# A two-block transformer kernel in float32 halves: the wide and narrow products of neighbouring units are put in mirrored order

## The chip, the cores and the metric

The kernel runs on one core of one Trainium2 chip. The metric is the device time of one execution in microseconds (us): the median of the timed runs. Traces come from one further execution under the hardware profiler. Engines are named as in the profile: PE is TensorE's matmuls, PEld its weight loads, DVE is VectorE, ACT is ScalarE, POOL is GpSimd, SP the engine that issues most of the transfers.

## The reference

256 tokens of width 1024 go through two blocks, each of depth one, all in float32. Cut to what matters here:

```python
# first block
h = rmsnorm(x) @ w_in                    # 1024 -> 6216: recurrence, attention, indexer, two gates
merged = sigmoid(gate_a) * ya + sigmoid(gate_b) * yb
x = x + merged @ w_out
up = rmsnorm(x) @ w_up                   # 1024 -> 2 * 3072
x = x + (gelu(conv(up[:, :3072])) * up[:, 3072:]) @ w_down
x = x + sigmoid(rmsnorm(x) @ w_ple_gate) * (p @ w_ple_proj)
# second block
gate, up = split(rmsnorm(x) @ ffn1_w_in) # 1024 -> 2 * 2816
x = x + 0.5 * (silu(gate) * up) @ ffn1_w_out
proj = rmsnorm(x) @ w_mix_in             # two attentions and their gates
merged = g_a * (y_a @ w_branch_a) + g_b * (y_b @ w_branch_b)
x = x + merged @ w_o
x = x + 0.5 * swiglu(rmsnorm(x))         # again 2 * 2816
return rmsnorm(x)
```

## The kernel before

Every float32 matrix product is made of three products of rounded parts. A weight `w` is split into `wh` (ACT rounds it, `round_unit`, L686) and `wl` (DVE subtracts, `rest_unit`, L1364). The activations are split the same way, and the high and the low part of a tile lie side by side. So a **wide** product has 512 columns: a 128x128 block of `wh` against the high and low part together. A **narrow** one has 256 columns: a block of `wl` against the high part. A weight block takes one wide and one narrow product.

The weights come in **units**, in the order of their use (200 in all), through a ring of three slots. A unit is mostly 1024x256 weights, that is 16 blocks, two halves (`s`) of eight (`k`). For each unit the chain is: a transfer into `raw`, ACT's rounding, DVE's subtraction, the unit's products on PE, which raise `mm_done`, and then the readers of its PSUM bank. The semaphore `rest` counts units whose `wl` is there, and PE waits for it at a unit's start (`unit_ready`). `read_d` and `read_a` count the banks that DVE and ACT have read.

Each engine's program is written out by hand, so the order of the work is that of the code. Four places matter here.

- `both_halves` (L2023) does one unit: 16 wide products, then 16 narrow. The up projections `UP1` (24 units, first block), `UP2` and `UP3` (22 each) are such units in `ffn_up`, nearly all of them in a loop of three units per pass. Unit `r` waits for `rest` of its own weights and for the reader of unit `r - 3`. In `UP1` DVE does for each unit: `add_halves` (L1787, which adds the two halves of the bank and frees it), two scalings (L1799), the product of the unit before (L1826), two taps of a convolution (L1816), and the subtraction for unit `r + 3` (L1364).
- `GB` is the gate of the attention branch in the first block: four units (L2485, L2488). A unit has two halves with a PSUM bank each, and each half is eight wide products, then eight narrow. The second half waits for its bank: ACT's tanh of the group before (L924, L925) in the first unit, DVE's sum of the bank (L1678) of the half three earlier in the later ones.
- `gate_unit` (L2651) does twelve units of the second block's projection in the same way (L2663, L2666). They stand between pieces of attention. The second half waits for `half_added`, which counts DVE's sums of a half's bank (L1934): half `h` needs the sum of half `h - 3`.
- `ffn_down` does the down projections `DN1` and `DN2`: eight chunks of 128 outputs, each from three pieces `r` of eight or seven blocks. In seven chunks a piece is its wide products (L2612), then its narrow ones (L2615).

The waits of the second halves, as they are written:

```python
if h < 3:
    pe.wait_ge(read_a, READ_BY["A"][group(U["QA"]) + 3 + h + 1])
elif h in (9, 10):
    pe.wait_ge(read_a, READ_BY["A"][group(U["QA"]) + h + 1 + 1])
else:
    pe.wait_ge(half_added, 8 if h == 8 else h - 2)
```

## Time and profile before

| | us |
|---|---|
| median of 3 timed runs | 1040.97 |
| lowest and highest | 1040.64, 1041.13 |
| the profiled execution: its span, first to last instruction | 1038.5 |
| PE busy | 1030.8 |
| PEld busy | 929.1 |
| DVE busy | 787.8 |
| ACT busy | 583.8 |
| POOL busy | 180.2 |

The page gives the span as the time of the profiled execution; the timed runs take 2.5 us more, which is what lies before the first and after the last instruction. PE counts as busy from the start of a product to its modelled end, and a product's row overlaps the next one's. So the step between two products is read from their starts, not from their durations.

### The profile page before, as it was taken

Reading aid. Unit: us, or ns where it says so; the run is one execution under the profiler, and the core shown is the slowest. Engines: PE = TensorE matmul, PEld = TensorE weight load, DVE = VectorE, ACT = ScalarE, POOL = GpSimd, SP = SyncE. Lnnn points to the kernel's source line nnn. Section 1 sums busy time; section 2 is a strip of 40 time slices with the busy share of each in tenths; the row PEclk is TensorE's granted clock in tenths of the full one; section 3 lists DMA queues with packets and bytes.
Section 4 is the critical chain, followed back from the end, with each engine's and each line's share of the span. In section 5 each row is a group of like instructions: output and inputs, shape, how many; then the busy total and the mean of one; then the engine's idle time right before and its main releaser. Section 6 shows DMA issues by size and latency. Waiting matters only on the chain.

```text
span 1038.5 us, 17300 instructions
## 1 busy us (share of the span) xinstructions
PE 1030.8 (99%) x6552; PEld 929.1 (89%) x6552; DVE 787.8 (76%) x956; ACT 583.8 (56%) x803; POOL 180.2 (17%) x200
## 2 busy tenths in 40 slices
PE   9999999999999999999999999999999999999997
PEld 7999998899888888899888888998889998888886
DVE  5899876958999997558888866577787688887653
ACT  5765799546656555367544544445576455554532
POOL 0300000122312221022322221010000222222200
PEclk9999999999999999999999999999999999999999
DMA  8744375756767677556767665664534557666551
GB/s 258 239 152 142 122 218 190 241 163 166 199 170 194 179 199 203 175 166 185 206 188 199 176 183 171 194 211 151 174 124 161 183 163 203 192 180 194 172 193 41
DMA packets 270751, 187.42 MB, mean 180 GB/s; under 512 B 6535, under 2 KB 259526, under 8 KB 270694
## 3 DMA queue, kind: packets, MB, share of 16 engines
q1 hardware_dynamic: 270430, 186.28, 60.1%
q8 instruction: 40, 0.66, 0.3%
q10 hardware_dynamic: 264, 0.35, 0.1%
q14 instruction: 17, 0.14, 0.0%
HBM read 185.46 MB, written 1.08 MB: 180 GB/s over the span
## 4 chain that ended last, share of the span: by engine, by line
PE 86%; DVE 9%; issue 3%; ACT 2%; DVEq 0%; ACTq 0%; POOL 0%; POOLq 0%
PE psum L2029 19%; PE psum L2067 15%; PE psum L2034 10%; PE psum L2612 6%; PE psum L2663 4%; DVE wl L1364 4%; PE psum L2615 3%; PE psum L2004 2%; PE psum L2666 2%; PE psum L2005 2%; PE psum L2006 2%; PE psum L2570 2%; PE psum L2568 2%; PE psum L2569 2%; DVE logit L1816 2%
## 5 line engine op out<-in xcount | busy, mean ns | idle before, releaser
L1364 DVE TENSOR_TENSOR wl<-raw,wh 128x2048 fp32r<-128x2048 f32 (+3 forms) x198 | 415.7, 2112 | 87.4 <-ACT wh L686 87.2
L686 ACT ACTIVATE wh<-raw 128x2048 fp32r<-128x2048 f32 (+3 forms) x199 | 328.5, 1667 | 46.3 <-PE psum L2570 25.0
L2029 PE MATMUL psum<-parts,wh 128*128 128x512 f32 x1226 | 294.3, 391 | 0.0
L2029 PEld LDWEIGHTS psum<-parts,wh 128*128 128x128 f32 x1226 | 224.8, 188 | 43.9 <-DVE wl L1364 0.5
L2034 PEld LDWEIGHTS psum<-parts,wl 128*128 128x128 f32 x1226 | 158.0, 191 | 6.5
L2034 PE MATMUL psum<-parts,wl 128*128 128x256 f32 x1226 | 160.0, 283 | 0.0
L2067 PE MATMUL psum<-parts,wh 128*128 128x256 f32 x864 | 157.0, 286 | 0.0
L2067 PEld LDWEIGHTS psum<-parts,wh 128*128 128x128 f32 x864 | 133.9, 192 | 1.1 <-issue 0.7
L2067 PE MATMUL psum<-parts,wl 128*128 128x256 f32 x432 | 119.6, 283 | 0.0
L1057 ACT ACTIVATE page_q<-psum 128x512 f32<-128x512 f32 x68 | 40.4, 594 | 121.5 <-PE psum L2034 121.5
L1303 POOL CAST parts<-page_g 128x256 f32 x68 | 40.7, 598 | 294.1 <-DVE page_g L1826 294.1
L2067 PEld LDWEIGHTS psum<-parts,wl 128*128 128x128 f32 x432 | 81.8, 192 | 0.0
L2612 PE MATMUL psum<-parts,wh 128*128 128x512 f32 x322 | 81.3, 393 | 0.1
L1787 DVE TENSOR_TENSOR page_x<-psum,page_q 128x512 f32<-128x512 f32 x68 | 46.7, 686 | 31.3 <-ACT page_q L1057 31.3
L2612 PEld LDWEIGHTS psum<-parts,wh 128*128 128x128 f32 x322 | 57.8, 189 | 11.0 <-POOL parts L1305 0.4
L1305 POOL TENSOR_TENSOR parts<-page_g,parts 128x256 f32 x68 | 62.4, 918 | 12.0 <-POOL parts L1303 11.8
L2004 PE MATMUL psum<-parts,wh 128*128 128x256 f32 x190 | 54.5, 287 | 0.1
L2005 PE MATMUL psum<-parts,wh 128*128 128x256 f32 x190 | 53.7, 283 | 0.0
L2006 PE MATMUL psum<-parts,wl 128*128 128x256 f32 x190 | 53.7, 283 | 0.0
L2663 PE MATMUL psum<-parts,wh 128*128 128x512 f32 x192 | 49.1, 398 | 0.0
L2615 PEld LDWEIGHTS psum<-parts,wl 128*128 128x128 f32 x322 | 44.2, 190 | 3.2
L2615 PE MATMUL psum<-parts,wl 128*128 128x256 f32 x322 | 45.2, 282 | 0.0
(288 smaller groups left out, 1377.4 us busy)
## 6 DMA issues: line engine op xcount, KB each, us to landing
raw<-in_ffn_w_in SPq DMA_DIRECT2D x88, 512.0 KB
raw<-in_w_up SPq DMA_DIRECT2D x48, 512.0 KB
raw<-in_w_in SPq DMA_DIRECT2D x23, 1024.0 KB
raw<-in_w_mix_in SPq DMA_DIRECT2D x20, 1024.0 KB
raw<-in_w_down SPq DMA_DIRECT2D x24, 512.0 KB
raw<-in_ffn_w_out SPq DMA_DIRECT2D x10, 1024.0 KB
raw<-in_ffn_w_out SPq DMA_DIRECT2D x16, 448.0 KB
raw<-in_ffn_w_out SPq DMA_DIRECT2D x10, 512.0 KB
```

What stands on the lines that cost most here:

```text
L686: act.activation(place(wh, u), place(raw, u), ACT.Copy).then_inc(rounded, 1)
L1305: pool.tensor_tensor(low, src, high.bitcast(F32), ALU.subtract).then_inc(lo_done, 1)
L1364: dve.tensor_tensor(place(wl, u), place(raw, u), place(wh, u).bitcast(F32), ALU.subtract).then_inc(rest, 1)
L2004: mm(ps, w, high, start=first, stop=False)
L2005: mm(ps, w, low, start=False, stop=False)
L2006: return mm(ps, wl[:, slot, w0:w0 + P], high, start=False, stop=last)
L2029: mm(banks[base + s], wh[:, u % RING, w:w + P], both[:, t0 + k, :, :].rearrange("p h t -> p (h t)"), start=(k == 0), stop=False)
L2034: ins = mm(banks[base + s][:, 0:T], wl[:, u % RING, w:w + P], both[:, t0 + k, 0, :], start=False, stop=(k == K - 1))
L2067: ins = mm(bank(group(u))[:, s * T:(s + 1) * T], w, (low if j == 1 else high)[:, t0 + k, :], start=(k == 0 and j == 0), stop=(k == K - 1 a ...
L2612: mm(ps, wh[:, slot(u), w0 + k * P:w0 + k * P + P], hidden[:, k0 + k, :, :].rearrange("p h t -> p (h t)"), start=(k0 + k == 0), stop=False)
L2615: ins = mm(ps[:, 0:T], wl[:, slot(u), w0 + k * P:w0 + k * P + P], hidden[:, k0 + k, 0, :], start=False, stop=(k0 + k == sum(pieces) - 1))
L2663: mm(gate_bank(h), wh[:, u % RING, k * 256 + s * P:k * 256 + s * P + P], hx[:, 16 + k, :, :].rearrange("p h t -> p (h t)"), start=(k == 0) ...
```

## The change

It reorders products on PE. No product is added or taken away, and the programs of the other engines are the same. `both_halves` is split into `wide` and `narrow`, and `mirrored` takes two units (or two halves) `u` and `v`: all wide products of `u`, then the waits of `v`, the first wide products of `v` (its first `k`), all narrow products of `u`, all narrow ones of `v`, and the other wide ones of `v`. `GB` and `gate_unit` use it for the two halves of a unit. `ffn_up` uses it for pairs of units; its loop now has six units per pass. In `ffn_down` the middle piece (`r == 1`) of a chunk does its narrow products first.

```diff
+            def mirrored(first, second, ready, both, t0):
+
+                (u, places), (v, others) = first, second
+                wide(u, places, both, t0)
+                ready()
+                wide(v, others, both, t0, (0,))
+                done = narrow(u, places, both, t0)
+                narrow(v, others, both, t0, last=False)
+                return done, wide(v, others, both, t0, range(1, K), last=True)
...
+                half_free(2 * m)
+                first, second = mirrored((u, ((0, gate_b_bank(2 * m)),)), (u, ((1, gate_b_bank(2 * m + 1)),)),
+                                         lambda: half_free(2 * m + 1), xx, 0)
+                first.then_inc(gate_b_half, 1)
+                second.then_inc(mm_done, 1)
...
-                begun, single = 3, n_hidden - 4 if name == "UP3" else n_hidden // 3 * 3
-                with pe.Fori(0, (single - begun) // 3) as i:
-                    for r in range(3):
-                        pe.wait_ge(read_d, READ_BY["D"][g0 + begun + r - 2] + 3 * i)
-                        split_pair(u0 + begun + r, RING_BASE[r], i, both)
-                for r in range(single, n_hidden):
+                begun, single = 3, n_hidden - 4 if name == "UP3" else n_hidden // 2 * 2 - 1
+
+                def ready(r, i=0):
+                    pe.wait_ge(read_d, READ_BY["D"][g0 + r - 2] + 6 * i)
+                    unit_ready(u0 + r, 2 * i)
+
+                def two(r, i=0):
+                    ready(r, i)
+                    first, second = mirrored((u0 + r, pair_places(RING_BASE[r % 3])), (u0 + r + 1, pair_places(RING_BASE[(r + 1) % 3])),
+                                             lambda: ready(r + 1, i), both, 0)
+                    first.then_inc(mm_done, 1)
+                    second.then_inc(mm_done, 1)
+                loops = (single - begun) // 6
+                with pe.Fori(0, loops) as i:
+                    for r in range(begun, begun + 6, 2):
+                        two(r, i)
+                for r in range(begun + 6 * loops, single - 1, 2):
+                    two(r)
+                for r in range(single - (single - begun) % 2, n_hidden):
                     pe.wait_ge(read_d, READ_BY["D"][g0 + r - 2])
                     split_pair(u0 + r, RING_BASE[r % 3], 0, both)
...
-                        for k in range(nk):
-                            if c == 0 and r == 2:
-                                pe.wait_ge(lo_done, lows + k0 + k + 1)
...
+                        for narrow_now in ((True, False) if r == 1 else (False, True)):
+                            for k in range(nk):
+                                if c == 0 and r == 2 and not narrow_now:
+                                    pe.wait_ge(lo_done, lows + k0 + k + 1)
...
+                h0, h1 = half_number(e, 0), half_number(e, 1)
+                half_free(h0)
+                first, second = mirrored((u, ((0, gate_bank(h0)),)), (u, ((1, gate_bank(h1)),)), lambda: half_free(h1), hx, 16)
+                first.then_inc(half_done, 1)
+                second.then_inc(mm_done, 1)
```

So there are ten pairs in `UP1` (units 3 to 22), nine in `UP2` (3 to 20) and seven in `UP3` (3 to 16); units 0 to 2 and the last ones stay as they were.

On PE, one unit in the loop of `UP1` (one row for a unit's first product with its wait, one for the rest of its wide products, one for its narrow ones) stood before as:

```order
L2058 REGISTER_ALU [waits read_d]
L2029 MATMUL psum<-parts,wh 128x512 [waits rest]
L2029 MATMUL psum<-parts,wh 128x512 x15
L2034 MATMUL psum<-parts,wl 128x256 x16
L2538 REGISTER_ALU
```

A pair of units stands there now as:

```order
L2080 REGISTER_ALU [waits read_d]
L2029 MATMUL psum<-parts,wh 128x512 [waits rest]
L2029 MATMUL psum<-parts,wh 128x512 x15
L2558 REGISTER_ALU
L2080 REGISTER_ALU [waits read_d]
L2029 MATMUL psum<-parts,wh 128x512 [waits rest]
L2029 MATMUL psum<-parts,wh 128x512
L2038 MATMUL psum<-parts,wl 128x256 x32
L2029 MATMUL psum<-parts,wh 128x512 x14
```

The second unit's waits for `read_d` and `rest` have moved ahead of the first unit's 16 narrow products.

On PE, the gate unit `e = 14` of the second block (halves 12 and 13) stood before as:

```order
L2663 MATMUL psum<-parts,wh 128x512 [waits half_added,rest]
L2663 MATMUL psum<-parts,wh 128x512 x7
L2666 MATMUL psum<-parts,wl 128x256 x8
L2663 MATMUL psum<-parts,wh 128x512 [waits half_added]
L2663 MATMUL psum<-parts,wh 128x512 x7
L2666 MATMUL psum<-parts,wl 128x256 x8
```

It stands there now as:

```order
L2029 MATMUL psum<-parts,wh 128x512 [waits half_added,rest]
L2029 MATMUL psum<-parts,wh 128x512 x7
L2029 MATMUL psum<-parts,wh 128x512 [waits half_added]
L2038 MATMUL psum<-parts,wl 128x256 x16
L2029 MATMUL psum<-parts,wh 128x512 x7
```

The second half's wait for `half_added` has moved ahead of the first half's eight narrow products; the four units of `GB` have the same form.

On PE, the first two pieces of a later chunk of `DN1` (`r = 0` and `r = 1`) stood before as:

```order
L2612 MATMUL psum<-parts,wh 128x512 [waits rest,read_d]
L2612 MATMUL psum<-parts,wh 128x512 x7
L2615 MATMUL psum<-parts,wl 128x256 x8
L2612 MATMUL psum<-parts,wh 128x512 [waits rest]
L2612 MATMUL psum<-parts,wh 128x512 x7
L2615 MATMUL psum<-parts,wl 128x256 x8
```

They stand there now as:

```order
L2650 MATMUL psum<-parts,wh 128x512 [waits rest,read_d]
L2650 MATMUL psum<-parts,wh 128x512 x7
L2647 MATMUL psum<-parts,wl 128x256 x8
L2647 MATMUL psum<-parts,wl 128x256 [waits rest]
L2647 MATMUL psum<-parts,wl 128x256 x7
L2650 MATMUL psum<-parts,wh 128x512 x8
```

The waits stay at the pieces' starts; only the kinds of product have changed places in the middle piece.

## Rows read from the trace of the kernel before

**Rows 1.** The page: span, PE's busy time, PE's granted clock in 40 slices.
```profile
span 1038.5 us, 17300 instructions
PE 1030.8 (99%) x6552; PEld 929.1 (89%) x6552; DVE 787.8 (76%) x956; ACT 583.8 (56%) x803; POOL 180.2 (17%) x200
...
PEclk9999999999999999999999999999999999999999
```

**Rows 2.** Timeline of PE, `UP1`, units 14 and 15: start, length, engine, line, count.
```profile
327.99 3.82 PE L2029 MATMUL psum<-parts,wh 128*128 128x512 f32 x16
331.64 2.08 PE L2034 MATMUL psum<-parts,wl 128*128 128x256 f32 x16
333.55 3.82 PE L2029 MATMUL psum<-parts,wh 128*128 128x512 f32 x16
```

**Rows 3.** Timeline of PE, a stretch of 512-column products alone (second block's values).
```profile
739.69 0.39 PE L2145 MATMUL psum<-wh,parts 128*128 128x512 f32 x1
...
741.73 0.39 PE L2145 MATMUL psum<-wh,parts 128*128 128x512 f32 x1
```

**Rows 4.** Timeline of DVE, `UP1`: subtractions for units 14 and 15, bank of unit 13.
```profile
324.04 2.28 DVE L1364 TENSOR_TENSOR wl<-raw,wh 128x2048 fp32r<-128x2048 f32 x1
...
329.75 2.28 DVE L1364 TENSOR_TENSOR wl<-raw,wh 128x2048 fp32r<-128x2048 f32 x1
331.95 0.68 DVE L1787 TENSOR_TENSOR page_x<-psum,page_q 128x512 f32<-128x512 f32 x1
```

**Rows 5.** Timeline of DVE, `UP1`: the subtraction for unit 22.
```profile
369.69 2.28 DVE L1364 TENSOR_TENSOR wl<-raw,wh 128x2048 fp32r<-128x2048 f32 x1
```

**Rows 6.** Timeline of PE: units 22 and 23 of `UP1` begin.
```profile
372.52 3.82 PE L2029 MATMUL psum<-parts,wh 128*128 128x512 f32 x16
...
378.09 1.09 PE L2029 MATMUL psum<-parts,wh 128*128 128x512 f32 x4
```

**Rows 7.** Timelines of DVE, PEld and PE: the fifth piece of `DN1`.
```profile
393.43 1.63 DVE L1364 TENSOR_TENSOR wl<-raw,wh 128x1024 fp32r<-128x1024 f32 x1
...
395.11 0.30 PEld L2612 LDWEIGHTS psum<-parts,wh 128*128 128x128 f32 x2 [0.33 <-DVE wl L1364]
...
395.45 0.40 PE L2612 MATMUL psum<-parts,wh 128*128 128x512 f32 x1
```

**Rows 8.** Timeline of DVE, `UP2`: the subtraction for unit 12.
```profile
541.42 2.83 DVE L1364 TENSOR_TENSOR wl<-raw,wh 128x2048 fp32r<-128x2048 f32 x1 [0.49 <-ACT wh L686]
```

**Rows 9.** Timeline of PE, `UP2`: unit 12 begins.
```profile
549.61 2.68 PE L2029 MATMUL psum<-parts,wh 128*128 128x512 f32 x11
```

**Rows 10.** Timelines of PE and DVE, gate unit `e = 14`: its first half, the sum of half 10.
```profile
758.08 2.14 PE L2663 MATMUL psum<-parts,wh 128*128 128x512 f32 x8
760.06 1.10 PE L2666 MATMUL psum<-parts,wl 128*128 128x256 f32 x8
...
760.13 0.68 DVE L1934 TENSOR_REDUCE page_g<-psum 128x256 f32<-128x512 f32 x1
```

**Rows 11.** Timeline of DVE: the attention scores after `e = 12`, which that sum stands behind.
```profile
751.44 0.69 DVE L1570 SCALAR_TENSOR_TENSOR logit<-psum,bias 128x512 f32<-128x512 f32 x1 [1.34 <-PE psum L2350]
```

**Rows 12.** Timelines of PE and DVE, gate unit `e = 8`: first narrow products, sum of half 2.
```profile
716.57 1.11 PE L2666 MATMUL psum<-parts,wl 128*128 128x256 f32 x8
...
716.35 0.69 DVE L1934 TENSOR_REDUCE page_y<-psum 128x256 f32<-128x512 f32 x1
```

**Rows 13.** The same of gate unit `e = 16`: first narrow products, sum of half 14.
```profile
773.82 1.11 PE L2666 MATMUL psum<-parts,wl 128*128 128x256 f32 x8
...
773.47 0.68 DVE L1934 TENSOR_REDUCE page_g<-psum 128x256 f32<-128x512 f32 x1
```

**Rows 14.** Timelines of PE and ACT, first unit of `GB`: first narrow products, the last tanh that its second half needs.
```profile
159.88 1.11 PE L2488 MATMUL psum<-parts,wl 128*128 128x256 f32 x8
...
159.75 0.50 ACT L925 ACTIVATE page_y<-psum,prm 128x256 f32<-128x256 f32 x1
```

**Rows 15.** DMA queues from 279 to 281 us: packets, MB, share of 16 engines' time.
```profile
q8 instruction: 1, 0.02, 3.7%
```

More of the change, by code:

```diff
@@ L2020, in split_half, with wide @@
                 return ins
-            def both_halves(u, base, both, t0=0, ks=range(K), before=None):
+            def wide(u, places, both, t0=0, ks=range(K), before=None, last=False):
                 for k in ks:
@@ L2026, in both_halves, with narrow, pair_places @@
                         before(k)
-                    for s in range(2):
+                    for s, ps in places:
                         w = k * 256 + s * P
-                        mm(banks[base + s], wh[:, u % RING, w:w + P], both[:, t0 + k, :, :].rearrange("p h t -> p (h t)"),
-                           start=(k == 0), stop=False)
+                        ins = mm(ps, wh[:, u % RING, w:w + P], both[:, t0 + k, :, :].rearrange("p h t -> p (h t)"),
+                                 start=(k == 0), stop=(last and k == K - 1))
+                return ins
+            def narrow(u, places, both, t0=0, ks=range(K), last=True):
                 for k in ks:
-                    for s in range(2):
+                    for s, ps in places:
                         w = k * 256 + s * P
-                        ins = mm(banks[base + s][:, 0:T], wl[:, u % RING, w:w + P], both[:, t0 + k, 0, :],
-                                 start=False, stop=(k == K - 1))
-                return ins
+                        ins = mm(ps[:, 0:T], wl[:, u % RING, w:w + P], both[:, t0 + k, 0, :],
+                                 start=False, stop=(last and k == K - 1))
+                return ins
+            def pair_places(base):
+                return tuple((s, banks[base + s]) for s in range(2))
+            def both_halves(u, base, both, t0=0, ks=range(K), before=None):
+                wide(u, pair_places(base), both, t0, ks, before)
+                return narrow(u, pair_places(base), both, t0, ks)
+            def mirrored(first, second, ready, both, t0):
[6 more added lines that the diff above has]
+                return done, wide(v, others, both, t0, range(1, K), last=True)
             def split_pair(u, base, i3=0, both=xx, t0=0):
@@ L2477, in _, with half_free @@
                 unit_ready(u)
-                for s in range(2):
-                    h = 2 * m + s
+                def half_free(h):
                     if h < 3:
@@ L2534, in ffn_up @@
                 split_pair(u0 + 2, RING_BASE[2], 0, both)
[L2535 to L2540 removed]
+                begun, single = 3, n_hidden - 4 if name == "UP3" else n_hidden // 2 * 2 - 1
[15 more added lines that the diff above has]
+                for r in range(single - (single - begun) % 2, n_hidden):
                     pe.wait_ge(read_d, READ_BY["D"][g0 + r - 2])
                     split_pair(u0 + r, RING_BASE[r % 3], 0, both)
[L2543 removed]
+                    if name == "UP3" and single <= r < n_hidden - 2:
                         turn_residual(r - single)
@@ L2608, in ffn_down @@
                     else:
-                        for k in range(nk):
-                            if c == 0 and r == 2:
-                                pe.wait_ge(lo_done, lows + k0 + k + 1)
-                            mm(ps, wh[:, slot(u), w0 + k * P:w0 + k * P + P],
-                               hidden[:, k0 + k, :, :].rearrange("p h t -> p (h t)"), start=(k0 + k == 0), stop=False)
-                        for k in range(nk):
-                            ins = mm(ps[:, 0:T], wl[:, slot(u), w0 + k * P:w0 + k * P + P], hidden[:, k0 + k, 0, :],
-                                     start=False, stop=(k0 + k == sum(pieces) - 1))
+                        for narrow_now in ((True, False) if r == 1 else (False, True)):
+                            for k in range(nk):
+                                if c == 0 and r == 2 and not narrow_now:
+                                    pe.wait_ge(lo_done, lows + k0 + k + 1)
+                                if narrow_now:
+                                    ins = mm(ps[:, 0:T], wl[:, slot(u), w0 + k * P:w0 + k * P + P], hidden[:, k0 + k, 0, :],
+                                             start=False, stop=(k0 + k == sum(pieces) - 1))
+                                else:
+                                    ins = mm(ps, wh[:, slot(u), w0 + k * P:w0 + k * P + P],
+                                             hidden[:, k0 + k, :, :].rearrange("p h t -> p (h t)"), start=(k0 + k == 0), stop=False)
                     ins.then_inc(mm_done, 1)
@@ L2653, in gate_unit, with half_free @@
                 unit_ready(u)
-                for s in range(2):
-                    h = half_number(e, s)
+                def half_free(h):
                     if h < 3:
```

15 lines of the change are left out of this document (removed).

## The prediction

> **What bounds the kernel now.** I read the page first: PE is busy for 1030.8 of the 1038.5 us, and its granted clock is full in all 40 slices [rows 1]. A busy PE could still be a PE that waits, so I then read starts in the timeline. In the loop of `UP1` unit 14 starts at 327.99 and unit 15 at 333.55 [rows 2]: a unit takes 5.56 us, 3.65 for 16 wide products and 1.91 for 16 narrow ones, with no hole, and the loop's jump back lies between these two units. So time can come from two things only: the step between products, and new waits of PE.
>
> **What the order of widths is worth.** In a stretch of 512-column products alone nine of them take 741.73 - 739.69 = 2.04 us, 0.2267 each [rows 3]. Sixteen would take 3.63; after narrow ones they take 3.65 [rows 2]. The narrow ones go at 1.91 / 16 = 0.12 from first to last, so the switch from wide to narrow costs nothing that two decimals show. A switch from narrow to wide therefore costs about 0.02 us; I bound it by 0 and 0.03. The change takes away one such switch per pair in the up projections (10 + 9 + 7), one per chunk in seven chunks of each down projection (14), and four in `GB`: 44 in all, 0.9 us (0 to 1.3). In the twelve gate units of the second block the switch in a unit's middle stays and attention mostly stands between units, so I count nothing there.
>
> [...]
>
> **What the waits cost.** The second unit or half of a pair now needs its bank and its weights before the first one's narrow products instead of behind them: 1.91 us earlier in the up projections, about 0.95 in `GB` and the gate units. So I looked at each of these places for how long the thing waited for had been ready. Two prices come from the one clean wait in the trace, at the fifth piece of `DN1`: DVE ends at 393.43 + 1.63 = 395.06, PE's weight load starts at 395.11, and the second product comes 395.45 - 395.11 = 0.34 after the first instead of 0.23 [rows 7]. So a wait ends 0.05 us after its releaser and costs another 0.11, because the load that is otherwise made ahead isn't. I take both; the bounds are 0 and 0.16.
>
> *`UP1`.* DVE needs 329.75 - 324.04 = 5.71 us for a unit here [rows 4] and PE 5.56 [rows 2]. DVE falls behind. The weights of unit 14 are ready at 326.32, 1.67 before its start; those of unit 15 at 332.03, 1.52 before [rows 2, 4]; those of unit 22 at 369.69 + 2.28 = 371.97, 0.55 before 372.52 [rows 5, 6]. Needed 1.91 earlier, the weights are late for every second unit of a pair from about unit 12 on. These waits don't add up, since DVE sets the pace in all of them; the last one, unit 22, decides. It starts at 371.97 + 0.05 + 0.11; then the pair still has 2 wide, 32 narrow and 14 wide products, 0.45 + 3.84 + 3.20 = 7.49, and unit 23 starts at 379.62 instead of 378.09 [rows 6]: +1.53. This holds if DVE's own times stay. The first unit of a pair ends about 0.45 later than before (two wide products of its partner), plus the delay; DVE reads unit 13's bank at 331.95, 3.96 after that unit's end [rows 2, 4], and later units later still, so there is room. At the fifth piece of `DN1` PE waited anyway: its load idled 0.33 us for DVE [rows 7], and with the slow second product this was about 0.4. PE now comes there 1.5 later and finds the weights, so 0.4 is given back, and two switches (0.04). Net +1.1 (0.9 to 1.3), with the ten pairs' switches already in it.
>
> *`UP2`, `UP3`.* No convolution here: the weights of unit 12 in `UP2` are ready at 541.42 + 2.83 = 544.25, 5.36 before 549.61 [rows 8, 9], so needing them 1.91 earlier costs nothing. If that cover went, each pair would pay as in `UP1`.
>
> *Gate units.* In unit `e = 14` the first half's wide products are done when its narrow ones start, at 760.06; there the second half's first wide product now stands. It needs DVE's sum of half 10, which ends at 760.13 + 0.68 = 760.81 [rows 10]. So PE waits 0.80 (with 0.05) and loses 0.11: 0.91. In `e = 8` it is 716.35 + 0.69 + 0.05 - 716.57 = 0.52, with 0.11 0.63 [rows 12]; in `e = 16` 773.47 + 0.68 + 0.05 - 773.82 = 0.38, 0.49 [rows 13]; `e = 18` repeats that pattern. In the other eight units the timeline shows the sum, or ACT's read, in time for the earlier need. These four do add up, if DVE's chain is dragged along by PE each time. It is: the sum of half 10 stands in DVE's queue behind the attention scores, the softmax and a subtraction of weights, and that chain begins with a row in which DVE idled 1.34 us for PE's scores [rows 11]. What is queued behind PE's wait (the narrow products, the next scores) moves by the same amount, and with it DVE's next chain. 0.63 + 0.91 + 0.49 + 0.49 = 2.5 (1.9 without the two prices).
>
> *`GB`.* The second half of its first unit needs ACT's tanh that ends at 159.75 + 0.50 = 160.25; the first half's wide products are done at 159.88 [rows 14]. So 0.37 + 0.05 + 0.11 = 0.53, less four switches, 0.08: +0.45. The later halves come with the sums just in time or earlier.
>
> *Down projections.* The pieces wait at their starts as before. Twelve more switches there and 16 in `UP2` and `UP3`: 28 x 0.02 = -0.56.
>
> **Sum.** +1.1 + 0.45 + 2.5 - 0.56 = +3.5 us. The profiled execution would go from 1038.5 to 1042.0; the timed median stood 2.5 us above that span, so I put the difference on the median: 1040.97 + 3.5 = **1044.5**. With no price for a wait's end and the largest switch it is +2.1, with no worth in a switch +4.4: 1043.1 to 1045.4 if the mechanism holds.
>
> **Rivals.**
>
> 1. *DVE's sums don't follow PE in the gate units.* Then the first wait puts PE behind for good and the next ones only top it up: 0.63, then 0.28, then none, 0.9 in place of 2.5. Sum +1.9: 1042.9, within 0.2%. For it: DVE has other work in its queue there. Against: rows 11.
>
> 2. *The waits don't bind, only the switches count.* If the second unit's weights were in time, the change would give 44 x 0.02: 1040.1. That is not slower, and it decides from the point where the weights are ready 1.91 us ahead in `UP1` and the sums 0.95 ahead in the gates. For it: that is so in `UP2` and `UP3` [rows 8, 9]. Against: 0.55 at unit 22 [rows 5, 6], and sums that end behind the new need [rows 10, 12, 13].
>
> 3. *A switch is worth nothing*: +4.4, 1045.4. For it only that one place with 3.65 against 3.63 is a small difference; against it, that it is the same in every unit I read.
>
> 4. *The longer loop.* Instructions come in blocks, one of which took 3.7% of 16 engines in 2 us, about 1.2 us [rows 15]. A pass of three units had 96 products; now it has six units and 192, each with its weight load. If a jump back finds its target gone, PE waits for a block: five jumps back (2 + 2 + 1) at up to 1.2 each, up to 6 on top of +3.5, 1045.7 to 1050.5. Against: a jump back cost nothing before [rows 2]. The Trainium skill says in "Runtime: NRT & Kernel Launch", section "Instruction fetch mechanics", that a taken branch whose target is outside the current two pages of 16 KiB forces a fetch before execution goes on, but also gives PE a memory of eight such pages; no row here shows which holds for the longer pass.
>
> **How the numbers follow.** The forecast has 0.66, rival 1 0.11, rival 2 0.06, rival 3 0.06, rival 4 0.08. The last 0.03 is for faster by over 0.2%: it takes 2.1 us, and 44 switches would have to be worth 0.05 each with no wait, more than rows 2 and 3 allow. A measurement of this kernel can tell about 0.2% from no change, 2.1 us. Slower by more: 0.66 + 0.06 + 0.08 = 0.80; within: 0.11 + 0.06 = 0.17. The range takes in the forecast with its bounds, rival 1 and rival 3, which is 0.83: 1042.4 to 1046.2, a little wider than the bounds for what a wait costs at places I haven't read.
>
> **What would show it.** In the changed kernel's trace DVE's weight subtractions in `UP1` should release PE's first wide product of units 14 to 22 (the even ones), and unit 23 should start 1.5 us later against the start of `UP1`. The wait in `DN1`'s fifth piece should be gone. DVE's sums should release the second halves in `e = 8`, 14, 16 and 18, and ACT's tanh that of the first unit of `GB`. `UP2` should be shorter by 0.2, with no wait. The forecast is wrong if PE never waits there, if the gate units' waits shrink one after the other (rival 1), or if there are holes in PE at the jumps back, once per pass (rival 4).

## The result, and the profile after

The changed kernel takes 1044.59 us (median of 5 runs, 1044.11 to 1044.78). The kernel before, run beside it, takes 1040.80 (1040.60 to 1041.13). The ratio is 1.0035, with a 95% interval of 1.0024 to 1.0046: slower by more than the 0.2% named above. Forecast were 1044.5 and a range of 1042.4 to 1046.2. In every run here that has both figures the time is 1.7 to 1.9 us above the span (1044.11 and 1042.3 in the execution below); the 2.5 given ahead sets a median beside the span of another execution.

The page of the changed kernel's profile, with the lines that answer to [rows 1]:

```profile
span 1042.3 us, 17274 instructions
...
PE 1032.7 (99%) x6552; PEld 927.7 (89%) x6552; DVE 788.4 (76%) x956; ACT 584.8 (56%) x803; POOL 177.8 (17%) x200
...
PEclk9999999999999999999999999999999999999999
```

The span grew by 3.8 us, PE's busy time only by 1.9, and the granted clock is full in every slice. PE does the same products; it waits more. I read where from the starts of PE's rows. The table gives the time from the first product of one unit to the first product of a later one, so what happens ahead of a stage doesn't enter. The columns e1 to e13 are experiments of the next section.

| stage (us) | before | change | e1 | e2 | e3 | e4 | e5 | e13 |
|---|---|---|---|---|---|---|---|---|
| `GB` and the branch products, to the output product | 67.08 | 67.51 | 67.55 | 67.55 | 67.08 | 67.58 | 67.08 | 67.08 |
| `UP1`, unit 0 to unit 23 | 129.63 | 131.23 | 131.17 | 129.62 | 129.62 | 131.18 | 129.62 | 129.45 |
| unit 23 and `DN1` | 73.26 | 72.70 | 72.70 | 73.22 | 73.17 | 72.87 | 73.28 | 72.70 |
| `UP2`, unit 3 to its end | 105.77 | 105.59 | 105.59 | 105.59 | 105.59 | 105.77 | 105.59 | 105.59 |
| `DN2` | 61.98 | 61.87 | 61.85 | 61.85 | 61.85 | 61.99 | 61.86 | 61.87 |
| gate units `e = 6` to 18, to the product ahead of 19 | 89.06 | 91.68 | 89.06 | 91.66 | 89.06 | 91.59 | 90.00 | 89.06 |
| `UP3`, unit 3 to its last unit | 101.94 | 101.83 | 101.81 | 101.83 | 101.81 | 101.94 | 101.81 | 101.81 |

The same stage with the same code repeats to some hundredths from kernel to kernel (in `DN1`, where PE waits for DVE, only to 0.2: 73.17 in e3, 73.37 in e8), so elsewhere differences of 0.1 us can be read here that the whole time can't show. What moves between these executions outside the table is mostly the first 10 us, where PE waits for the first data.

The timelines of PE, PEld and DVE in `UP1` of the changed kernel, units 14 and 22 (start, length, engine, line, count; in brackets the idle time before and what ended it):

```profile
324.59 2.28 DVE L1364 TENSOR_TENSOR wl<-raw,wh 128x2048 fp32r<-128x2048 f32 x1
...
326.92 0.30 PEld L2029 LDWEIGHTS psum<-parts,wh 128*128 128x128 f32 x2 [0.43 <-DVE wl L1364]
327.26 0.90 PEld L2038 LDWEIGHTS psum<-parts,wl 128*128 128x128 f32 x6
...
370.21 2.28 DVE L1364 TENSOR_TENSOR wl<-raw,wh 128x2048 fp32r<-128x2048 f32 x1
...
372.61 0.30 PEld L2029 LDWEIGHTS psum<-parts,wh 128*128 128x128 f32 x2 [0.50 <-issue]
...
380.20 1.52 PE L2029 MATMUL psum<-parts,wh 128*128 128x512 f32 x6
```

DVE's subtraction for unit 14 ends at 324.59 + 2.28 = 326.87, and the first weight load of the unit starts 0.05 later. The first load of unit 22 is put down to "issue"; DVE's subtraction for it ends at 372.49, 0.12 ahead of the load. I count it as the same wait, because it is gone in e13, where the weights come earlier; why it is 0.12 and not 0.05 isn't shown. Unit 23 starts at 380.20. A view of waits from 300 to 390 us sums them for PEld:

```profile
PEld psum L2029 <- DVE wl L1364: 2.2, 5, 0.5
PEld psum L2029 <- issue: 0.5, 1, 0.5
```

These are six waits, at the even units from 12 to 22. PEld runs ahead of PE and idles longer than PE does: PE's own loss in the six is 0.25 to 0.35 each, 1.76 in all.

The gate units `e = 8`, 14, 16 and 18, and the first unit of `GB`: the timeline of PE has one row for each second half's first wide product.

```profile
718.36 0.50 PE L2029 MATMUL psum<-parts,wh 128*128 128x512 f32 x1 [0.37 <-DVE page_y L1934]
...
760.82 1.30 PE L2029 MATMUL psum<-parts,wh 128*128 128x512 f32 x5
762.80 0.50 PE L2029 MATMUL psum<-parts,wh 128*128 128x512 f32 x1 [0.68 <-DVE page_g L1934]
763.14 1.11 PE L2038 MATMUL psum<-parts,wl 128*128 128x256 f32 x8
...
777.08 0.50 PE L2029 MATMUL psum<-parts,wh 128*128 128x512 f32 x1 [0.25 <-DVE page_g L1934]
...
791.37 0.50 PE L2029 MATMUL psum<-parts,wh 128*128 128x512 f32 x1 [0.24 <-DVE page_x L1934]
...
160.38 0.50 PE L2029 MATMUL psum<-parts,wh 128*128 128x512 f32 x1 [0.25 <-ACT page_y L925]
```

The five products at 760.82 take 1.30 where five steps of 0.2267 are 1.13: a row runs 0.16 past the start of the product that should follow. So an idle time of 0.68 means that the next product is 0.84 late, and the one behind it comes 763.14 - 762.80 = 0.34 after it, another 0.11: 0.95 us. The others are 0.64, 0.52 and 0.51, and 0.52 in `GB`.

What answers to [rows 7], the fifth piece of `DN1` (timeline of PEld), and to [rows 2], two pairs in `UP1` where the loop jumps back between units 8 and 9, inside the second row (timeline of PE):

```profile
394.94 3.51 PEld L2650 LDWEIGHTS psum<-parts,wh 128*128 128x128 f32 x16
...
293.59 4.00 PE L2038 MATMUL psum<-parts,wl 128*128 128x256 f32 x32
297.43 7.46 PE L2029 MATMUL psum<-parts,wh 128*128 128x512 f32 x32
304.72 0.51 PE L2038 MATMUL psum<-parts,wl 128*128 128x256 f32 x3
```

The wait in `DN1` is gone: the loads of the fifth piece follow without idle time. And 32 wide products across the jump take 304.72 - 297.43 = 7.29 us, 0.228 each: no hole.

### The profile page after: what moved, and what is told of

Same layout as the page of the kernel before. It is cut to its first block, busy times and chain, and to the rows that moved or that the text cites. A ratio compares the mean times of both kernels' runs of the same rounds, so it can differ in the third digit from the quotient of the medians.

```text
span 1042.3 us, 17274 instructions
## 1 busy us (share of the span) xinstructions
PE 1032.7 (99%) x6552; PEld 927.7 (89%) x6552; DVE 788.4 (76%) x956; ACT 584.8 (56%) x803; POOL 177.8 (17%) x200
## 3 DMA queue, kind: packets, MB, share of 16 engines
HBM read 185.46 MB, written 1.08 MB: 179 GB/s over the span
## 4 chain that ended last, share of the span: by engine, by line
PE 95%; DVE 2%; ACT 2%; issue 1%; POOL 0%; ACTq 0%; POOLq 0%; DVEq 0%
PE psum L2029 31%; PE psum L2038 16%; PE psum L2089 15%; PE psum L2650 7%; PE psum L2647 4%; PE psum L2004 2%; PE psum L2005 2%; PE psum L2006 2%; PE psum L2601 2%; PE psum L2602 2%; PE psum L2603 2%; PE psum L2011 1%; PE psum L2370 1%; ACT wh L686 1%; PE psum L2167 1%; DVE wl L1364 1%
## 5 line engine op out<-in xcount | busy, mean ns | idle before, releaser
L2029 PE MATMUL psum<-parts,wh 128*128 128x512 f32 x1482 | 356.5, 392 | 2.0 <-DVE page_g L1934 0.9
L2029 PEld LDWEIGHTS psum<-parts,wh 128*128 128x128 f32 x1482 | 272.2, 188 | 61.4 <-DVE wl L1364 2.7
L2038 PEld LDWEIGHTS psum<-parts,wl 128*128 128x128 f32 x1482 | 187.4, 191 | 5.6
L2038 PE MATMUL psum<-parts,wl 128*128 128x256 f32 x1482 | 189.1, 283 | 0.0
L2089 PEld LDWEIGHTS psum<-parts,wh 128*128 128x128 f32 x864 | 133.9, 192 | 1.1 <-issue 0.7
L2089 PE MATMUL psum<-parts,wl 128*128 128x256 f32 x432 | 119.6, 283 | 0.0
L2089 PEld LDWEIGHTS psum<-parts,wl 128*128 128x128 f32 x432 | 81.8, 192 | 0.0
L2650 PE MATMUL psum<-parts,wh 128*128 128x512 f32 x322 | 78.6, 392 | 0.0
L2650 PEld LDWEIGHTS psum<-parts,wh 128*128 128x128 f32 x322 | 58.7, 189 | 11.4 <-POOL parts L1305 0.4
L1305 POOL TENSOR_TENSOR parts<-page_g,parts 128x256 f32 x68 | 60.2, 886 | 12.0 <-POOL parts L1303 11.8
L2006 PE MATMUL psum<-parts,wl 128*128 128x256 f32 x190 | 53.7, 283 | 0.0
L2647 PEld LDWEIGHTS psum<-parts,wl 128*128 128x128 f32 x322 | 42.3, 191 | 2.1
L2647 PE MATMUL psum<-parts,wl 128*128 128x256 f32 x322 | 43.0, 282 | 0.0
L1816 DVE SCALAR_TENSOR_TENSOR logit<-page_x,prm,logit 128x255 f32<-128x255 f32 (+1 forms) x48 | 30.6, 637 | 8.2 <-ACT logit L1079 5.4
```

The lines of the kernel that those rows point to most:

```text
L1305: pool.tensor_tensor(low, src, high.bitcast(F32), ALU.subtract).then_inc(lo_done, 1)
L2006: return mm(ps, wl[:, slot, w0:w0 + P], high, start=False, stop=last)
L2029: ins = mm(ps, wh[:, u % RING, w:w + P], both[:, t0 + k, :, :].rearrange("p h t -> p (h t)"), start=(k == 0), stop=(last and k == K - 1))
L2038: ins = mm(ps[:, 0:T], wl[:, u % RING, w:w + P], both[:, t0 + k, 0, :], start=False, stop=(last and k == K - 1))
L2089: ins = mm(bank(group(u))[:, s * T:(s + 1) * T], w, (low if j == 1 else high)[:, t0 + k, :], start=(k == 0 and j == 0), stop=(k == K - 1 a ...
L2647: ins = mm(ps[:, 0:T], wl[:, slot(u), w0 + k * P:w0 + k * P + P], hidden[:, k0 + k, 0, :], start=False, stop=(k0 + k == sum(pieces) - 1))
```

## The experiments

Each changes the code of the changed kernel or of the one before, and ran beside the kernel before on one chip. The medians of the kernel before differ by 0.3 us from set to set (1040.70 to 1041.01), so a difference between medians of different sets is good to some tenths only, and the stages of the table decide.

| | median us | before us | ratio, 95% interval |
|---|---|---|---|
| e1 gates as before | 1041.92 | 1041.01 | 1.0009, 1.0000 to 1.0018 |
| e2 `UP1` as before | 1043.51 | 1041.01 | 1.0023, 1.0014 to 1.0033 |
| e3 only unwaited places | 1040.30 | 1041.01 | 0.9994, 0.9985 to 1.0003 |
| e4 waits alone | 1044.97 | 1041.01 | 1.0041, 1.0028 to 1.0055 |
| e5 one gate unit | 1040.91 (1 run) | 1040.74 | none |
| e6 DVE's loop written out | 1044.25 | 1040.74 | 1.0033, 1.0021 to 1.0046 |
| e8 more switches | 1040.96 | 1040.74 | 1.0002, 0.9992 to 1.0011 |
| e9 combined, DVE written out | 1041.41 | 1040.74 | 1.0006, 0.9997 to 1.0015 |
| e10 POOL held, changed kernel | 1044.50 | 1040.86 | 1.0037, 1.0023 to 1.0050 |
| e11 POOL held, combined | 1041.44 | 1040.86 | 1.0006, 0.9997 to 1.0015 |
| e12 POOL held, kernel before | 1040.52 | 1040.86 | 0.9997, 0.9988 to 1.0006 |
| e13 second step held, combined | 1039.63 | 1040.70 | 0.9990, 0.9981 to 0.9999 |

**e1, the gate units back.**

```diff
-                first, second = mirrored((u, ((0, gate_bank(h0)),)), (u, ((1, gate_bank(h1)),)), lambda: half_free(h1), hx, 16)
+                wide(u, ((0, gate_bank(h0)),), hx, 16)
+                narrow(u, ((0, gate_bank(h0)),), hx, 16).then_inc(half_done, 1)
+                half_free(h1)
+                wide(u, ((1, gate_bank(h1)),), hx, 16)
+                narrow(u, ((1, gate_bank(h1)),), hx, 16).then_inc(mm_done, 1)
```

> The changed kernel with the twelve gate units of the second block in their order of before. Theory (four early waits of 0.65, 0.95, 0.51 and 0.51 us add up there): 2.6 us less than the changed kernel, about 1042.0, ratio to before 1.001; the second block's last up projection starts 1.3 us later than before, not 3.9. Rival (the waits only shift DVE and PE against each other, and what the first one costs is the whole cost): 0.65 to 0.95 less, about 1043.8. Rival (the time comes from elsewhere, the longer loop or the projections): no less, 1044.6.

Measured: 1041.92, 2.67 less than the changed kernel, and the stage is back at 89.06 from 91.68, which is 2.62. The four waits make up the whole of it. That the waits only shift the engines against each other is refuted.

**e2, `UP1` back.** In `two`, for `UP1` alone: `both_halves` of the first unit, `ready` of the second, `both_halves` of the second.

> The changed kernel with the units of UP1 in their order of before, still six to a pass of the loop; UP2, UP3, the down projections, GB and the gate units stay mirrored. Theory (DVE's weights come late for every second unit of UP1, and the last of these waits decides): no wait in UP1, its unit 23 starts about 129.6 us after its unit 0 as before instead of 131.2, the wait of about 0.4 at DN1's fifth piece is back, and the whole is 1.1 us less than the changed kernel, about 1043.5. Rival (a longer pass of the loop costs by itself): the same time as the changed kernel, 1044.6. Rival (the waits in UP1 add up, six of them at 0.26 to 0.35): 1.7 less, 1042.9.

Measured: 1043.51, 1.08 less than the changed kernel. `UP1` takes 129.62 with the pass of six units as it did with three, so the longer pass costs nothing. In `DN1` the wait is back (timeline of PEld in e2):

```profile
396.62 1.48 PEld L2655 LDWEIGHTS psum<-parts,wh 128*128 128x128 f32 x7 [0.61 <-DVE wl L1364]
```

Of the 1.60 that `UP1` lost in the change 0.5 had been given back here. That is why taking the waits away gains 1.1 and not 1.6.

**e3, only where nothing is late.** e1 and e2 together, with `GB` back in the same way.

> Only the places where nothing was late are in the new order: UP2, UP3 and the down projections (9 + 7 pairs, 14 chunks). UP1, GB and the gate units are as before. Theory (a switch from narrow to wide costs 0.02 us): 30 x 0.02 = 0.6 us less than before, 1040.2, of which 0.2 between the starts of UP2's first and last pair. Rival (a switch is worth nothing): 1040.8, and the stretches of UP2 and UP3 as long as before to 0.05 us. Rival (the longer loop costs something): more than 1040.8.

Measured: 1040.30, 0.7 less than before, which the interval doesn't tell from nothing. The stages do: `UP2` 0.18 less, `DN2` 0.13, `UP3` 0.13. That the order is worth nothing is refuted; nine pairs gave 0.18, 0.02 each as forecast.

**e4, the waits alone.**

```diff
                 wide(u, places, both, t0)
                 ready()
-                wide(v, others, both, t0, (0,))
                 done = narrow(u, places, both, t0)
-                narrow(v, others, both, t0, last=False)
-                return done, wide(v, others, both, t0, range(1, K), last=True)
+                wide(v, others, both, t0)
+                return done, narrow(v, others, both, t0)
```

and the middle pieces of the down projections are back in the order of before.

> The waits stand where the change puts them, ahead of the first unit's or half's narrow products, but the products are in the order of before (wide, narrow, wide, narrow), in the down projections too. Theory (the early wait is the whole cost, the order of widths a small gain): the same waits in UP1, the gate units and GB as in the changed kernel to 0.1 us, and 0.6 to 0.9 us more than the changed kernel for the switches that are back, 1045.2 to 1045.5. Rival (a switch is worth nothing): 1044.6 as the changed kernel. Rival (the new order itself costs, by the accumulation going back and forth between banks): less than the changed kernel, down to 1040.8.

Measured: 1044.97, a little under the range forecast for it. Summed over the table it takes 0.5 more than the changed kernel, not 0.6 to 0.9: in `UP1` the ten switches that are back don't show (131.18 against 131.23), because DVE's weights set the pace there. The stages are clearer: `UP1` 131.18 and the gates 91.59 with the products in their old order, and `UP2`, `DN2` and `UP3` back at the times of before. The cost of the change is the place of the waits, and the gain is the order of the products.

**e5, one gate unit.** e3 with `mirrored` for `e = 14` alone.

> Of the places where something was late, only the gate unit e = 14 is mirrored; UP2, UP3 and the down projections are mirrored too (30 switches less, about 0.5 us). Theory (DVE's chain starts from PE's scores each time, so each wait is its own): PE waits at e = 14 by 0.95 us as in the changed kernel, though the wait of 0.65 at e = 8 ahead of it is gone, and no gate unit behind it waits; from the start of e = 12 to that of e = 19 it takes 48.85 + 0.95 = 49.8 us. Rival (DVE's sums don't follow PE, and the wait at e = 8 had pushed PE back): the wait is 0.65 longer, 1.6. Rival (the delay is caught up later, at a wait that PE has anyway): the wait is 0.95, but the last up projection starts less than 0.95 later than with no gate unit mirrored.

Measured: the stage takes 90.00, 0.94 more than before. The timeline of PE at the wait:

```profile
760.64 0.50 PE L2029 MATMUL psum<-parts,wh 128*128 128x512 f32 x1 [0.65 <-DVE page_g L1934]
760.98 2.08 PE L2038 MATMUL psum<-parts,wl 128*128 128x256 f32 x16
```

Here 0.65 and 0.16 and 0.11 are 0.92, where the wait ahead of it is gone, against 0.95 with it. So each wait is its own: DVE's chain follows PE. Nor is it caught up later: from the end of that stage to unit 3 of `UP3` it takes 73.97, against 73.98 in e3.

**e6, DVE's loop over `UP1` written out.** What makes DVE need 5.71 us per unit? In the changed kernel, as before, the first taps are shorter than the later ones. I took the loop's register for it.

```diff
-                loops = (n_hidden - 3) // 3
+                loops = 1 if with_conv else (n_hidden - 3) // 3
```

> The changed kernel, with DVE's loop over the units of UP1 written out, so that the conv weights' places are constants and not from a register. In the trace of before the two taps take 0.60 and 0.77 us and a wait of 0.06 each in the loop, and 0.48 and 0.50 in the units ahead of it, which are written out and follow each other by 4.95 us instead of 5.71. Theory (DVE's pace makes the weights late in UP1): with a pace below PE's 5.56 no wait is left there, unit 23 starts 129.4 us after unit 0 (131.2 in the changed kernel, 129.6 before), DN1 has no wait at its fifth piece, and the whole takes 1.8 less than the changed kernel, 1042.8. Rival (another engine's pace stands behind DVE's, ACT's rounding or the transfers): the waits stay, 1044.6. Rival (DVE stops for the longer code): the waits stay or grow.

Measured: no change, 1044.25, the same six waits. The timelines of DVE and POOL in e6, one unit (POOL's second step left out):

```profile
351.73 1.63 DVE L1816 SCALAR_TENSOR_TENSOR logit<-page_x,prm,logit 128x255 f32<-128x255 f32 x2
351.77 0.40 POOL L1303 CAST parts<-page_g 128x256 f32 x1 [4.39 <-DVE page_g L1826]
...
353.28 2.28 DVE L1364 TENSOR_TENSOR wl<-raw,wh 128x2048 fp32r<-128x2048 f32 x1
...
358.99 2.28 DVE L1364 TENSOR_TENSOR wl<-raw,wh 128x2048 fp32r<-128x2048 f32 x1
```

The two taps take 1.63 though their operands are constants, and the unit 5.71. The register isn't it: this theory fell. In the timelines of DVE and POOL of the changed kernel the tap pair of unit 1 and one of a later unit stand beside POOL's two steps like this:

```profile
267.34 1.02 DVE L1816 SCALAR_TENSOR_TENSOR logit<-page_x,prm,logit 128x255 f32<-128x255 f32 x2
268.28 2.28 DVE L1364 TENSOR_TENSOR wl<-raw,wh 128x2048 fp32r<-128x2048 f32 x1
...
267.52 0.56 POOL L1303 CAST parts<-page_g 128x256 f32 x1 [18.44 <-DVE page_g L1826]
268.26 2.89 POOL L1305 TENSOR_TENSOR parts<-page_g,parts 128x256 f32 x1 [0.18 <-POOL parts L1303]
...
357.36 1.52 DVE L1816 SCALAR_TENSOR_TENSOR logit<-page_x,prm,logit 128x255 f32<-128x255 f32 x2 [0.25 <-ACT logit L1079]
358.80 2.28 DVE L1364 TENSOR_TENSOR wl<-raw,wh 128x2048 fp32r<-128x2048 f32 x1
...
357.29 0.40 POOL L1303 CAST parts<-page_g 128x256 f32 x1 [4.39 <-DVE page_g L1826]
357.87 0.73 POOL L1305 TENSOR_TENSOR parts<-page_g,parts 128x256 f32 x1 [0.18 <-POOL parts L1303]
```

In unit 1 DVE's taps start first and take 1.02, and POOL's second step takes 2.89. In the later unit the tap waits 0.25 for ACT, POOL starts first, its steps take 0.40 and 0.73, and the taps take 1.52. In each stretch one of the two is slowed by the other.

**e8, more switches.** The kernel before, with `UP2`'s loop units cut by `k`:

```diff
-                        split_pair(u0 + begun + r, RING_BASE[r], i, both)
+                            for k in range(K):
+                                ins = both_halves(u0 + begun + r, RING_BASE[r], both, ks=(k,))
+                            ins.then_inc(mm_done, 1)
```

> The kernel before, with the 18 loop units of UP2 cut by k: two wide products, then two narrow ones, eight times. That is eight switches from narrow to wide per unit instead of one, 126 more in all, with the same products, waits and places. Theory (0.02 us a switch): 2.5 us more than before, 1043.4, all of it between the starts of unit 3 and unit 21 of UP2 (100.2 us before, 102.7 then). Rival (a switch is worth nothing, only the stretch as a whole differs): 100.2 and 1040.8. Rival (what costs is spread over the products behind a switch, so that frequent switches cost less each): between, under 1.5.

Measured: 1040.96, and 100.32 us from unit 3 to unit 21 in place of 100.20. That is 0.12 for 126 switches, not 2.5. The timeline of PE in e8:

```profile
550.26 0.63 PE L2029 MATMUL psum<-parts,wh 128*128 128x512 f32 x2
550.73 0.39 PE L2034 MATMUL psum<-parts,wl 128*128 128x256 f32 x2
550.96 0.63 PE L2029 MATMUL psum<-parts,wh 128*128 128x512 f32 x2
...
553.05 0.40 PE L2029 MATMUL psum<-parts,wh 128*128 128x512 f32 x1
```

Two wide products after narrow ones take 0.47, where two steps of 0.2267 are 0.45, and the two narrow ones then take 0.23 and not 0.24. Four such rounds take 553.05 - 550.26 = 2.79. Over the 18 units it is 100.32 / 18 = 5.573 per unit, against 100.20 / 18 = 5.567 for a unit in one piece; 16 steps of 0.2267 and 16 of 0.12 without any loss would be 5.547. So one switch per unit costs 0.020, and eight cost 0.026 together. What the wide products lose behind a switch is nearly regained by the narrow ones when the blocks are short.

**e9, all that was good together, with e6.** e3 with the pairs of `UP1` mirrored, and DVE's loop written out.

> All three up projections and the down projections in the new order, DVE's loop in UP1 written out, GB and the gate units in the order of before. Theory: no early wait is left, 40 switches are gone and with DVE's faster pace the wait at DN1's fifth piece too: 0.20 in UP1, 0.53 in DN1, 0.18 in UP2, 0.12 in DN2 and 0.14 in UP3 are 1.2 us less than before, 1039.8. Rival (DVE's pace isn't the cause): the six waits of UP1 stay, 1.6 more, 1041.5.

Measured: 1041.41, the rival: the six waits are there, as in e6.

**e10, POOL after the taps.** In POOL's loop, ahead of the first step (and with the last three units written out, since unit 23 has no taps behind it):

```diff
                     pool.wait_ge(prod_done, prods + r + 1 + 3 * i)
+                    if name == "UP1" and r < n_hidden - 1:
+                        pool.wait_ge(taps, 2 * (r + 2) + 6 * i)
                     at = ...
```

> The changed kernel; in UP1 POOL's split of a product (L1303, L1305) waits until DVE has done the two taps that follow. In the trace of before POOL's split of units 0 and 1 runs beside DVE's weight subtraction (2.90 us for POOL's second step, 2.28 for DVE's subtraction as ever) and the taps take 0.48 and 0.50; from unit 2's split on POOL starts first, takes 0.40 and 0.74, and the taps take 0.57 to 0.60 and 0.76 to 0.78 and start later. DVE's written-out loop left this as it was. Theory (POOL's split in front of the taps holds DVE up by about 0.6 us per unit): the taps are at 0.48 and 0.50 throughout, DVE needs at most 5.2 us per unit, no wait is left in UP1, unit 23 starts 129.4 us after unit 0 (131.2 in the changed kernel), 1.8 less than the changed kernel, 1042.8. Rival (the hold-up moves to whatever DVE does beside POOL): the weight subtractions take 0.6 more and the six waits stay, 1044.6. Rival (POOL becomes late itself): waits for its low parts at DN1's first chunk, more than 1044.6.

Measured: 1044.50, no gain; `UP1` takes 131.47, and the first of now seven waits is even one pair earlier. The timelines of DVE and POOL in e10 show how:

```profile
353.56 2.28 DVE L1367 TENSOR_TENSOR wl<-raw,wh 128x2048 fp32r<-128x2048 f32 x1
...
356.48 1.15 DVE L1802 TENSOR_TENSOR page_x<-page_x,root 128x256 f32<-128x256 f32 x2
357.55 0.41 DVE L1829 TENSOR_TENSOR page_g<-page_x 128x256 f32<-128x256 f32 x1
358.21 1.11 DVE L1819 SCALAR_TENSOR_TENSOR logit<-page_x,prm,logit 128x255 f32<-128x255 f32 x2 [0.25 <-ACT logit L1079]
...
353.82 2.28 POOL L1305 CAST parts<-page_g 128x256 f32 x1 [2.50 <-DVE logit L1819]
356.28 0.74 POOL L1307 TENSOR_TENSOR parts<-page_g,parts 128x256 f32 x1 [0.18 <-POOL parts L1305]
```

The taps take 1.11, as hoped. But POOL's first step now lies beside DVE's subtraction and lasts as long as that does, 2.28, and its second step falls on the scalings: 1.15 in place of 0.76. ACT's first tap needs the scaled half, so it is later too. The hold-up has moved, as the first rival said, though not to the subtractions (2.28 as ever) but to the scalings, and DVE's unit is 5.70 as before.

**e11 and e12, the same in the combined version and in the kernel before.**

> All three up projections and the down projections in the new order, GB and the gate units in the order of before, POOL's split in UP1 held until the taps are done. Theory: no early wait is left, and with DVE's faster pace the wait of 0.4 at DN1's fifth piece is gone too: 0.20 less in UP1, 0.53 in DN1, 0.18 in UP2, 0.13 in DN2 and 0.14 in UP3 are 1.2 us less than before, 1039.6. Rival (the waits of UP1 stay): 1041.4 as with DVE's loop written out.

> The kernel before with POOL's split in UP1 held until the taps are done, and no other change. Theory (DVE's pace in UP1 shows in the kernel before at one place only, DN1's fifth piece): that wait of 0.4 is gone and nothing else moves, 1040.3, ratio 0.9996. Rival (DVE's pace isn't changed by it): 1040.7 and the wait is still there.

Measured: 1041.44 in e11, the rival. In e12 1040.52, which can't be told from before, and DVE's unit in `UP1` is 5.70 as in e10. The timeline of PEld at the fifth piece of `DN1` in e12:

```profile
395.22 1.47 PEld L2615 LDWEIGHTS psum<-parts,wh 128*128 128x128 f32 x7
397.03 0.19 PEld L2615 LDWEIGHTS psum<-parts,wh 128*128 128x128 f32 x1 [0.34 <-POOL parts L1307]
```

The wait for DVE is gone: the piece's first seven loads follow without idle time, because DVE's subtraction for it takes 1.23 here, and 1.63 in [rows 7]. But the eighth load waits for POOL, whose last low part is now late: that is the rival of e10 that POOL becomes late itself, at this one place. `DN1`'s stretch is so only 0.16 shorter, not 0.4, and DVE's pace in `UP1` is not what decides there.

**e13, only POOL's second step is held.**

```diff
                     pool.wait_ge(hi_done, base + r + 1 + 3 * i)
+                    if name == "UP1" and r < n_hidden - 1:
+                        pool.wait_ge(taps, 2 * (r + 2) + 6 * i)
                     pool.tensor_tensor(low, src, high.bitcast(F32), ALU.subtract).then_inc(lo_done, 1)
```

> As the run before last (all three up projections and the down projections in the new order, GB and the gate units as before), but only the second step of POOL's split in UP1 is held until the taps are done. With the whole split held the taps took 0.48, but POOL's second step then stood beside the scalings (1.16 us for two, 0.76 before), which come ahead of ACT's first tap, and DVE's unit stayed at 5.70. Theory (DVE and POOL take turns, so what counts is beside which of DVE's steps POOL's fall): the second step runs beside the weight subtraction and the adding of the halves, which reads PSUM; the scalings are back at 0.76, the second tap is at 0.50 instead of 0.77, and DVE needs 5.4 us per unit, under PE's 5.56. Then no wait is left in UP1, its unit 23 starts 129.4 us after unit 0, DN1 has no wait at its fifth piece, and the kernel takes 1.2 us less than before, 1039.7. Rival (POOL's work adds 0.7 to DVE's unit wherever it stands): the unit stays at 5.7, the waits stay, 1041.4. Rival (POOL's step gets ahead of the subtraction): the subtraction is longer by up to 0.74, and the waits grow.

Measured: 1039.63, 1.07 less than before, ratio 0.9990 (0.9981 to 0.9999), and 5 us less than the changed kernel; summed over the table it is 1.16 less than before. The timelines of DVE and POOL:

```profile
349.61 2.28 DVE L1367 TENSOR_TENSOR wl<-raw,wh 128x2048 fp32r<-128x2048 f32 x1
351.82 0.68 DVE L1790 TENSOR_TENSOR page_x<-psum,page_q 128x512 f32<-128x512 f32 x1
352.53 0.76 DVE L1802 TENSOR_TENSOR page_x<-page_x,root 128x256 f32<-128x256 f32 x2
...
354.28 1.11 DVE L1819 SCALAR_TENSOR_TENSOR logit<-page_x,prm,logit 128x255 f32<-128x255 f32 x2 [0.65 <-ACT logit L1079]
355.31 2.29 DVE L1367 TENSOR_TENSOR wl<-raw,wh 128x2048 fp32r<-128x2048 f32 x1
...
360.73 2.29 DVE L1367 TENSOR_TENSOR wl<-raw,wh 128x2048 fp32r<-128x2048 f32 x1
...
349.88 2.63 POOL L1307 TENSOR_TENSOR parts<-page_g,parts 128x256 f32 x1 [1.08 <-DVE logit L1819]
353.81 0.40 POOL L1303 CAST parts<-page_g 128x256 f32 x1 [1.30 <-DVE page_g L1829]
```

POOL's second step lasts from 349.88 to 352.51, beside the subtraction and then the adding of the halves, which stays at 0.68. The scalings are back at 0.76. DVE's units take 5.42 at the loop's start, which is its own pace, and from the middle of `UP1` on 5.70 and 5.42 in turn, 5.56 on average: it now follows PE. e13 differs from e11 only in that POOL's first step isn't held. The view of waits from 300 to 390 us has no row of PEld, `UP1` takes 129.45 and the fifth piece of `DN1` doesn't wait.

## Why the prediction was right, point by point

- **PE has no holes, so only steps and waits count.** Right: with waits and the order alone the table accounts for 3.7 of the span's 3.8 us, and the other 0.1 lies ahead of its first stage.
- **A wait's price, 0.05 and 0.11.** Right at the places read: loads 0.05 behind their releaser in `UP1`, the second product 0.34 behind the first in `e = 14`. At unit 22 the load came 0.12 behind, which the prediction didn't foresee and no run explains.
- **`UP1`, +1.53 at unit 23.** 1.60. The waits are at the units named (12 to 22, the even ones). e4 shows that the wait's place alone brings it, and e13 that it vanishes when DVE's unit is shorter.
- **The wait in `DN1` gives 0.4 back.** 0.56 with the seven chunks there, of which 0.14 were forecast as switches. Net of `UP1` and `DN1`: +1.04, forecast +1.1 less 0.1 for the other five chunks.
- **Gate units, +2.5.** 2.62: 0.64, 0.95, 0.52, 0.51 for the forecast 0.63, 0.91, 0.49, 0.49. Rival 1 is refuted by the trace, by e1 and by e5.
- **`GB`, +0.45.** +0.43.
- **`UP2`, `UP3` and the down projections.** No new waits, -0.18, -0.11, and -0.11 in `DN2`.
- **A switch costs 0.02.** As a sum over this change it held, so rival 3 is refuted by e3 and e4. As the price of every switch from narrow to wide it is the step that failed: e8's 126 further switches cost 0.001 each. The 0.02 holds behind a block of 16 narrow products, and short blocks give nearly all of it back. A change that counted many more switches would have been forecast wrongly. Rival 3's sum is also off: its +4.4 puts 44 switches back, but the forecast had taken only 34 off, since the ten of `UP1` change nothing while DVE sets the pace. It should be +4.2, and e4, which has the waits without the order, is 4.2 above before in the table.
- **The number.** The sum was +3.5; the medians differ by 3.8 (1044.59 - 1040.80), and the 0.3 more lies in small parts: the gate units (2.62 for 2.5), `UP1` with `DN1` (1.04 for 1.0), the switches of `UP2`, `UP3` and `DN2` (-0.40 for -0.46) and what lies ahead of `GB` (0.1). That the median came out 0.1 beside the forecast is partly luck: the forecast started from 1040.97, and the kernel before took 1040.80 in the set of the result.
- **Rivals 2 and 4.** The waits bind, so 2 is out. No hole at the jumps, and e2's `UP1` with the longer pass is as long as before: 4 is out.

What the prediction took as given was DVE's 5.71 us in `UP1`. The experiments show that part of it is DVE and POOL taking turns, and that the cost in `UP1` hung on it. In part so did the wait at `DN1`'s fifth piece, as e12 shows. The waits of the gate units and of `GB` were not mended otherwise than by their old order.

## What to carry to other kernels

Before products are regrouped by kind, look up for each group how long the thing that its first product waits for has been ready: a wait that moves ahead of other work costs what it lacks there, and small gains in the steps don't pay for it. Waits behind a chain that starts from the waiting engine add up; a delay that an engine was going to meet anyway, further on, is partly given back. Where an engine just misses another's pace, look at what runs beside its slow instructions before its own code, and ask which instruction a moved step will fall on next, and who waits for the moved step itself.

## What was unexpected of the hardware

DVE and POOL hold each other up. POOL's rounding takes 0.40 us when DVE is the one that is slowed, and 2.28 when it starts 0.26 behind DVE's subtraction of 2.28; DVE's two taps take 1.02 to 1.11 when POOL is slowed or elsewhere, and 1.52 to 1.63 when they stand beside POOL's two steps and POOL isn't slowed. The slowed instruction ends a fixed time behind the other's end, however long that one was: DVE's tap 0.28 behind POOL's step, POOL's rounding 0.26 and its second step 0.6 behind DVE's subtraction. That is how it looks when one stands still until the other is done; with both going on at a lower speed the end would depend on how long they overlap. DVE's sum of two halves, one of them read from PSUM, stays at 0.68 beside POOL.

The Trainium skill says this in "SBUF — State Buffer", section "SBUF: two separate sides": an operation of VectorE with two inputs in SBUF and one of GpSimd that reads SBUF take turns at a shared pair of ports, and the one that starts first holds it for its whole instruction. The traces agree where the starts lie apart: in the stretches of e10 and e13 above, the one that started 0.20 to 0.26 later was slowed, and in the later unit of the changed kernel DVE's tap, 0.07 behind POOL's rounding. Where they nearly meet, the rows don't show who had the ports first. In e6 DVE's tap starts 0.04 ahead of POOL's rounding and is the slowed one; in unit 1 of the changed kernel POOL's second step starts 0.02 ahead of the subtraction and is slowed.

A switch between widths costs less each, the more often it comes: 0.020 us for one switch per unit, behind 16 narrow products, and 0.026 for eight in a unit where two and two alternate. Why, no run here shows.
